# A two-layer hybrid decoder step: the last norm formed token by token, a copy moved from VectorE to ScalarE, and two pieces of weight splitting moved ahead

## What was changed

The diff, cut to its core. TensorE in the tail:

```diff
+            def token_sums(x, c, start, stop):
+
+                for q in range(2):
+                    t = c * HT + q * P
+                    nc.tensor.matmul(ps[:, 4, 2 * c + q:2 * c + q + 1], x[:, t:t + P], CC[:, C_ONE:C_ONE + 1],
+                                     start=start and c + q == 0, stop=stop, skip_group_check=True)
+                t = c * HT + 2 * P
+                return nc.tensor.matmul(ps[0:HT - 2 * P, 4, 4 + c:5 + c], x[:, t:t + HT - 2 * P], CC[:, C_ONE:C_ONE + 1],
+                                        start=False, stop=stop, skip_group_check=True)
...
             for c in range(2):
-                pe.wait_ge(half_evac2, c + 1)
-                pe.wait_ge(acc_ready, DEPTH * NH - 1)
-                nc.tensor.matmul(ps[:, 6 + c, 0:HT], ones, accu[:, c * HT:(c + 1) * HT], start=True, stop=False)
+                token_sums(accu, c, True, False)
+            pe.wait_ge(sq_ready, DEPTH * NH + KD - 1)
+            for c in range(2):
+                token_sums(ta[:, 0, :], c, False, False)
+            for c in range(2):
                 pe.wait_ge(half_sq, c + 1)
-                nc.tensor.matmul(ps[:, 6 + c, 0:HT], ones, ta[:, 1, c * HT:(c + 1) * HT], start=False, stop=True
-                                 ).then_inc(half_sum, 1)
+                token_sums(ta[:, 1, :], c, False, True).then_inc(half_sum, 1)
+            pe.wait_ge(half_rec, 1)
+            pe.wait_ge(half_evac2, 2)
...
+                    nc.tensor.matmul(ps[:, 6 + c, q * P:(q + 1) * P], R[:, 2 * c + q:2 * c + q + 1].broadcast_to([P, P]), ident,
+                                     start=True, stop=True)
```

ACT in plain blocks:

```diff
+            def plain_v(L, hid, n):
+
+                act.wait_ge(ta_ready, up_first(L, hid) + n + 1)
+                if n > 1:
+                    act.wait_ge(g_ready, up_first(L, hid) + n - 1)
+                A_(halves(tb[:, n % 2, :]), pair(4 * (n % 2) + 2), ACT.Copy, scale=-1.0).then_inc(evac, 1)
+
             def up_silu(L, hid, n):
+                if n < plain(L, hid):
+                    plain_v(L, hid, n)
                 act.wait_ge(ta_ready, up_first(L, hid) + n + 1)
```

ACT in `ffn` (DVE's `next_low` alike):

```diff
-                    if n == 0 and L and not hid:
-                        form_scaled(act, L, nj, hid, 3)
+                    if n == 0 and np > 1:
+                        if L:
+                            form_scaled(act, L, nj, hid, 3)
                         for q in range(2):
                             next_high(2, q)
```

ACT in the tail:

```diff
             gate_half(1)
+            A_(nlam[:, 0:1], eps, ACT.Sqrt)
             square_half(1)
-            root_half(0)
-            root_half(1)
+            act.wait_ge(half_sum, 2)
+            A_(R[:, 0:6], ps[:, 4, 0:6], ACT.Sqrt, scale=1.0 / D, bias=eps).then_inc(half_root, 1)
```

DVE in `ffn`:

```diff
-                    if n:
+                    if n and n == np == 1:
+                        up_low(L, nb, hid, n, 2)
+                        up_u(L, nb, hid, 0)
+                        up_sums(L, nb, hid, 2)
+                        up_g(L, hid, 0)
+                    elif n:
                         up_u(L, nb, hid, n - 1)
-                        up_v(L, hid, n - 1)
-                    if n >= np:
-                        up_low(L, nb, hid, n, 2)
-                    if n:
+                        if n > np:
+                            up_v(L, hid, n - 1)
+                        if n >= np:
+                            up_low(L, nb, hid, n, 2)
                         up_g(L, hid, n - 1)
```

DVE in the tail:

```diff
+            dve.wait_ge(half_root, 1)
+            V.reciprocal(R[:, 0:6], R[:, 0:6]).then_inc(half_rec, 1)
+            dve.wait_ge(half_r, 1)
             for m in range(KD):
-                V.scalar_tensor_tensor(out=yT[:, m, :], in0=X[:, m, :], scalar=gains[:, 64 + m:65 + m], in1=R[:, :],
+                V.scalar_tensor_tensor(out=halves(yT[:, m, :]), in0=halves(X[:, m, :]), scalar=gains[:, 64 + m:65 + m], in1=pair(6),
```

More of the change, by code:

```diff
@@ L1352, in _ @@
                 last.then_inc(half_product, 1)
-            for c in range(2):
-                pe.wait_ge(half_evac2, c + 1)
-                pe.wait_ge(acc_ready, DEPTH * NH - 1)
-                nc.tensor.matmul(ps[:, 6 + c, 0:HT], ones, accu[:, c * HT:(c + 1) * HT], start=True, stop=False)
-                pe.wait_ge(half_sq, c + 1)
-                nc.tensor.matmul(ps[:, 6 + c, 0:HT], ones, ta[:, 1, c * HT:(c + 1) * HT], start=False, stop=True
-                                 ).then_inc(half_sum, 1)
+            def token_sums(x, c, start, stop):
[6 more added lines that the diff above has]
+                                        start=False, stop=stop, skip_group_check=True)
+            pe.wait_ge(half_ones, 1)
+            pe.wait_ge(acc_ready, DEPTH * NH + KD - 2)
+            for c in range(2):
+                token_sums(accu, c, True, False)
[3 more added lines that the diff above has]
+            for c in range(2):
+                pe.wait_ge(half_sq, c + 1)
+                token_sums(ta[:, 1, :], c, False, True).then_inc(half_sum, 1)
+            pe.wait_ge(half_rec, 1)
+            pe.wait_ge(half_evac2, 2)
+            n4 = HT - 2 * P
+            for c in range(2):
+                for q in range(2):
+                    nc.tensor.matmul(ps[:, 6 + c, q * P:(q + 1) * P], R[:, 2 * c + q:2 * c + q + 1].broadcast_to([P, P]), ident,
+                                     start=True, stop=True)
+                last = nc.tensor.matmul(ps[:, 6 + c, 2 * P:HT], R[0:n4, 4 + c:5 + c].broadcast_to([n4, P]), CC[0:n4, C_ID:C_ID + n4],
+                                        start=True, stop=True)
+            last.then_inc(half_r, 1)
         def split_chunk_act(act, L, nj, m, par, ready):
@@ L2045, in up_v @@
                 v = halves(tb[:, n % 2, :])
-                if n < plain(L, hid):
-                    V.tensor_scalar(v, pair(4 * (n % 2) + 2), -1.0, None, ALU.mult).then_inc(evac, 1)
-                else:
-                    dve.wait_ge(up_copy, 4 * formed(L, hid, n) + 4)
-                    TT(v, pair(4 * (n % 2) + 2), v, ALU.add).then_inc(evac, 1)
+                dve.wait_ge(up_copy, 4 * formed(L, hid, n) + 4)
+                TT(v, pair(4 * (n % 2) + 2), v, ALU.add).then_inc(evac, 1)
             def up_g(L, hid, n):
@@ L2076, in ffn @@
                 for n in range(KF):
-                    if n:
+                    if n and n == np == 1:
[4 more added lines that the diff above has]
+                    elif n:
                         up_u(L, nb, hid, n - 1)
-                        up_v(L, hid, n - 1)
-                    if n >= np:
-                        up_low(L, nb, hid, n, 2)
-                    if n:
+                        if n > np:
+                            up_v(L, hid, n - 1)
+                        if n >= np:
+                            up_low(L, nb, hid, n, 2)
                         up_g(L, hid, n - 1)
-                    if np <= n + 1 < KF:
+                    if np <= n + 1 < KF and not n == np == 1:
                         up_sums(L, nb, hid, n + 1)
-                    if (n if L == 0 or hid else n > 1) or np == 1:
+                    if n > 1 or np == 1:
                         next_low(n + 1, 0)
@@ L2089, in ffn @@
                         form_low(dve, L, hid, 3)
-                    if (n if L == 0 or hid else n > 1) or np == 1:
+                    if n > 1 or np == 1:
                         next_low(n + 1, 1)
-                    if n == 0 and L and not hid:
-                        form_sums(dve, L, hid, 3)
+                    if n == 0 and np > 1:
+                        if L:
+                            form_sums(dve, L, hid, 3)
                         for q in range(2):
@@ L2685, in _ @@
                 TT(halves(pg[:, 1, 0, :]), pair(4), halves(R[:, :]), ALU.mult).then_inc(pg_ready, 1)
-                if L + 1 < DEPTH:
-                    square_sum(4)
+                if L + 1 == DEPTH:
+                    dve.drain()
+                    V.memset(ps[:, 4, 4:6], 1.0).then_inc(half_ones, 1)
+                square_sum(4)
                 dve.wait_ge(sg_ready, L + 1)
@@ L2715, in _ @@
                 TT(X[:, KD - 1, t], X[:, KD - 1, t], pg[:, 1, 1, t], ALU.add).then_inc(half_x, 1)
-            for c in range(2):
-                dve.wait_ge(half_root, c + 1)
-                V.reciprocal(R[:, c * HT:(c + 1) * HT], R[:, c * HT:(c + 1) * HT])
-            dve.drain()
+            dve.wait_ge(half_root, 1)
+            V.reciprocal(R[:, 0:6], R[:, 0:6]).then_inc(half_rec, 1)
+            dve.wait_ge(half_r, 1)
             for m in range(KD):
-                V.scalar_tensor_tensor(out=yT[:, m, :], in0=X[:, m, :], scalar=gains[:, 64 + m:65 + m], in1=R[:, :],
+                V.scalar_tensor_tensor(out=halves(yT[:, m, :]), in0=halves(X[:, m, :]), scalar=gains[:, 64 + m:65 + m], in1=pair(6),
                                        op0=ALU.mult, op1=ALU.mult).then_inc(y_ready, 1)
```

17 lines of the change are left out of this document (7 added, 10 removed).

## The computation

```python
h = rmsnorm(x, w['norm_ffn1']);  x = x + 0.5 * swiglu(h, w['ffn1_w1'], w['ffn1_w3'], w['ffn1_w2'])
h = rmsnorm(x, w['norm_mix']);   u = h @ w['w_in']        # gated DeltaNet and differential attention on u, caches
x = x + m @ w['w_o']                                      # m: their gated merge
h = rmsnorm(x, w['norm_ffn2']);  x = x + 0.5 * swiglu(h, w['ffn2_w1'], w['ffn2_w3'], w['ffn2_w2'])
gate = sigmoid(rmsnorm(x, w['norm_ple']) @ w['w_ple_gate']);  x = x + gate * (ple @ w['w_ple'])
```

## The kernel as it stood

| | |
|---|---|
| median of 3 runs | 2624.42 us (2621.94 to 2625.93) |
| the profiled execution | 2621.86 us, its span 2620.1 us |
| TensorE busy | 2579.9 us, 98% |
| DVE, ACT, POOL busy | 1804.8 (69%), 1186.3 (45%), 126.0 (5%) |
| granted clock of TensorE, mean | 0.995 |

### One profiled run, no edit

How to read it: one execution, slowest core, us unless ns; L and a number is a source line. 1 busy time by engine, 2 the same in 40 slices (tenths; PEclk the granted TensorE clock), 3 DMA queues, 4 the chain that set the end, 5 groups by cost and what they waited for, 6 DMA issues and landing times.

```text
span 2620.1 us, 54264 instructions
## 1 busy us (share of the span) xinstructions
PE 2579.9 (98%) x22942; PEld 2442.7 (93%) x22942; DVE 1804.8 (69%) x2386; ACT 1186.3 (45%) x1644; POOL 126.0 (5%) x62
## 2 busy tenths in 40 slices
PE   9999999999999999999999999999999999999997
PEld 8999999976699999999999999999657999999997
DVE  7987447655676799844799863658466668988446
ACT  6655224413663565532455542334236535655223
POOL 0000000331000000000000000013310000000000
PEclk9999999999999999999999999999999999999998
DMA  4223233278422233322233322322873222323221
GB/s 154 97 96 103 90 124 99 82 240 282 145 82 85 77 112 100 115 97 83 81 113 98 110 94 92 132 90 95 289 257 104 94 81 81 112 96 117 89 96 63
DMA packets 142127, 304.44 MB, mean 116 GB/s; under 512 B 14962, under 2 KB 25202, under 8 KB 141426
## 3 DMA queue, kind: packets, MB, share of 16 engines
q1 hardware_dynamic: 141938, 301.79, 34.9%
HBM read 290.30 MB, written 11.44 MB: 115 GB/s over the span
## 4 chain that ended last, share of the span: by engine, by line
PE 92%; DVE 4%; ACT 1%; DVEq 1%; issue 1%; DMA 0%; SPq 0%; ACTq 0%
PE ps L683 34%; PE ps L780 29%; PE ps L731 14%; PE ps L813 3%; PE ps L984 2%; PE ps L1076 1%; PE ps L1139 1%; PE ps L1124 1%; PE ps L861 1%; PE ps L1095 1%; PE ps L866 1%; PE ps L888 1%; PE ps L1293 1%; DVE ring L1993 1%; PE ps L1153 0%
## 5 line engine op out<-in xcount | busy, mean ns | idle before, releaser
L683 PE MATMUL ps<-Gh,ring 128*128 128x260 f32 x2816 | 454.0, 283 | 2.2 <-DVE ring L1993 2.2
L683 PEld LDWEIGHTS ps<-Gh,ring 128*128 128x128 f32 x2816 | 386.0, 188 | 3.0 <-DVE ring L1993 3.0
L731 PE MATMUL ps<-Hh,ring 128*128 128x260 f32 x2048 | 342.2, 286 | 0.1
L731 PEld LDWEIGHTS ps<-Hh,ring 128*128 128x128 f32 x2048 | 285.2, 188 | 4.4 <-issue 2.3
L683 PE MATMUL ps<-Gl,ring 128*128 128x260 f32 x1408 | 282.5, 282 | 0.0
L1465 ACT ACTIVATE ring<-raw 128x2048 fp32r<-128x2048 f32 (+1 forms) x72 | 134.4, 1866 | 227.0 <-PE ps L683 122.4
L1465 ACT ACTIVATE ring<-rawd 128x1408 fp32r<-128x1408 f32 x64 | 88.4, 1381 | 319.3 <-PE ps L683 314.5
L780 PE MATMUL ps<-HS,UHb 128*128 128x260 f32 x1248 | 228.4, 283 | 4.0 <-DVE ULb L1993 4.0
L780 PE MATMUL ps<-XR,UHa 128*128 128x260 f32 x1248 | 231.0, 282 | 0.0
L1993 DVE TENSOR_TENSOR ring<-rawd,ring 128x1408 fp32r<-128x1408 f32 x64 | 104.0, 1625 | 182.7 <-ACT ring L1465 182.7
L780 PE MATMUL ps<-HS,UHa 128*128 128x260 f32 x1248 | 228.3, 283 | 0.0
(11 more groups left out here) (354 smaller groups left out, 5428.8 us busy)
## 6 DMA issues: line engine op xcount, KB each, us to landing
wodd<-in_ffn_up SPq DMA_DIRECT2D x88, 512.0 KB, 4.8
rawd<-in_ffn_down SPq DMA_DIRECT2D x128, 352.0 KB, 3.4
weven<-in_ffn_up SPq DMA_DIRECT2D x80, 512.0 KB, 4.7
kb<-in_cache_k SPq DMA_DIRECT2D x128, 256.0 KB, 4.1
kb<-in_cache_v SPq DMA_DIRECT2D x128, 256.0 KB, 3.9
raw<-in_w_in SPq DMA_DIRECT2D x56, 512.0 KB, 4.6
raw<-in_w_gate SPq DMA_DIRECT2D x32, 512.0 KB, 4.7
raw<-in_w_ab SPq DMA_DIRECT2D x16, 512.0 KB, 4.3
```

The lines of the kernel that those rows point to most:

```text
L683: last = nc.tensor.matmul(ps[:, bank + 2 * m + c, 0:HT], w, x[:, k0 + k, c * HT:(c + 1) * HT], start=starts and k == 0 and n == 0, stop=st ...
L731: last = nc.tensor.matmul(ps[:, 2 * m + c, 0:HT], w, x[:, k, c * HT:(c + 1) * HT], start=k == 0 and t == 0, stop=k == KD - 1 and t == 2)
```

## Measured

The edit hardly moved the run time (+0.3%).

The changed kernel takes 2632.69 us (median of 10 runs, 2629.23 to 2635.62), the kernel before 2625.9 us over its 10 runs (2621.94 to 2628.21). The ratio is 1.003, with an interval from 1.0021 to 1.0039: slower by 5.5 to 10.2 us; the medians are 6.8 us apart. The prediction had 2630.5 in a range from 2624.5 to 2634.5, and slower as the likelier side.

A forecast was written before the change was run, and what follows sets the result against it. TensorE, busy 98% of the span, was taken to bound the kernel. Terms 2.2 + 0.9 + 0 + 1.65 - 3.0 = +1.75, +6.55 with three clock falls, less 0.5, gave 2624.42 + 6.05 = 2630.5 us, range 2624.5 to 2634.5.

The forecast's parts named there:

- 0a: First FFN of layer 0: waits of 2.3 (ULa) and 2.1 (HS) replace one of 2.07; +2.2 us, bounds 0 to +3.
- the four waits: TensorE's waits after the change: 2.3 and 2.1 in layer 0's first FFN, about 4.6 in each layer's second.
- 1a: First FFN of layer 1: v and table load ahead of the first Silu fit in DVE's slack; 0 us, at worst +0.5.
- 0b and 1b, the fifth product: Second FFN of layers 0 and 1: wait for ULb becomes a longer one for ACT's copies, product starts 2.55 later.
- Both causes: Second FFNs' fifth product: table load no longer hidden, and later even with it hidden (ULb ahead of u); 1.25 each.
- The seventh product's wait: Second FFNs: its wait for one more ACT copy goes, giving back 0.9, since that copy now comes first.
- The clock: TensorE falls to 1.2 GHz after waits; 1.6 us per fall, three falls likeliest (0.42), 0.9 each after the long waits.
- The tail: Last large product to output passes: small products and a hidden table load; -3.0 us (-3.4 to -2.1).
- The rival that the tail gains nothing: Tail: small products at low clock or hand-overs 0.3 dearer each; +9 with three falls, 2633.5 us; chance 0.09.
- The sum: Whole kernel: +1.75 without falls, +6.55 with three, less 0.5 for the median run: +6.05, 2630.5 us.
- The waits simply go: Rival, FFNs and tail: ACT keeps up, 2.1, 4.0 and 3.0 are gained; -9.1, 2615.3 us; chance 0.07.
- the clock holds: Rival: TensorE stays at 2.4 GHz after the waits; +1.75, 2626.2 us, not slower; chance 0.10 (none or one fall).

The follow-up runs named there:

- e9: Changed kernel with VectorE's old order in each layer's second FFN, u ahead of ULb, v still on ScalarE; 2627.54 us, ratio 1.0013.
- e3: Changed kernel with the first formed block's two copies out of PSUM ahead of v, table load and Silu in each layer's second FFN; 2625.94 us, ratio 1.0011.
- e1: Changed kernel plus a one-column Silu ahead of the first block's v on ScalarE, so the table load runs there; 2626.91 us, ratio 1.0011.
- e5: Changed kernel with v waiting only for its block's matmuls and three copies put early in each layer's second FFN; 2616.13 us, ratio 0.9968.
- e2: Changed kernel with v on ScalarE waiting only for its own block's matmuls, not for u; 2622.79 us, ratio 0.9992.
- e6: Changed kernel with v of plain blocks back on VectorE, behind u; 2623.52 us, ratio 0.9990.
- e4: Kernel before with the change's new tail alone; 2621.78 us, ratio 0.9988.
- e7: Kernel before with the new tail, plus a 260-column product behind each of its 18 one-column products; ratio 1.0006.

## Afterwards

### Why the prediction was right, and where its terms were off

The sign and the size came out, 2632.69 for 2630.5, and by the mechanism that was forecast. Point by point:

- **0a.** The wait of 2.07 went, and the waits forecast in its place, for ULa and for HS, came. The chain between was added up rightly: from u of the first block to the last piece of HS 42.2 were forecast (33.8 to 76.0), 42.07 came (34.02 to 76.09), and 42.1 in e9. What it was off in is the start, which differs between executions. In the profiled one TensorE began 0.85 later and had the low clock until about 15.7 (in before until about 12.6), so that the fourth block waited only 1.09 for ULa, and a fall came behind the second wait: 3.28 in all, for 2.2 and 1.6 for a fall. In e9, with the same 0a and a start like that of before, VectorE was free for the third block's halves at 27.12 and not at 27.94, u came at 32.86, the fourth block waited 2.07 where 2.3 was forecast, and the product that needs HS started at 75.00. In e3 and e9 the fall came after the first of the two waits and took most of the second with it (0.46 left in e9), and the stretch is 1.6 to 1.9 longer than in before. So a fall ahead of a second wait cost nothing there: the four waits were not independent.
- **1a.** 0 forecast, 0 measured (413.66 in both).
- **0b and 1b, the fifth product.** 2.55 later forecast; 0b: 925.17 - 915.75 = 9.42, less the 6.75 by which the mixer before it ended later (816.16 - 809.41), 2.67; 1b: 2.72. Both causes are shown by e1 and e9. The seventh product's wait went, as forecast.
- **The clock.** Three falls, the number held likeliest, and as sure after the long waits as forecast. Their price was the wrong term: 1.6 each, taken from a fall after a wait of 2. From the fifth product to the seventh it is 2.98 without a fall or a wait (914.34 to 917.32 in e5), 4.42 to 4.47 with a fall after waits of 2.7 to 3.3 (e1, e2, e6, e9), and 5.31 in 0b and 5.15 in 1b of the changed kernel, where the slow stretch is 7 us long: 2.3 and 2.2 instead of 1.4 to 1.5. So 0b and 1b came to 3.48 and 3.99 for 2.5 and 3.25.
- **The tail.** 3.0 forecast, 1.45 measured, outside the bounds given (2.1 to 3.4). The sums took 4.3 (2616.89 to 2621.2; 4.1 to 4.4 forecast), 0.4 of it from the low clock (3.9 in e1, where it fell behind them), root and reciprocal 0.6 (0.5), the table load was hidden, and the spreading 3.4, for 1.5 to 2.5: it ran at half clock. The rival that the tail gains nothing for that reason was half true; it should have been the forecast's own bound.
- **The sum.** +6.05 forecast; the four places give 9.3 in the profiled execution, and 7.6 with 0a as in e9 (1.6 + 3.5 + 4.0 - 1.45), where the times of the whole say 6.8 by the medians and 7.9 by the ratio. With a fall in each, 3.8 was forecast for 0a, 2.5 for 0b, 3.25 for 1b and -3.0 for the tail. So 0a was priced too dear, the falls after the long waits too cheap and the tail too well; that the total came so near is in part luck, since these errors have different signs.

*The waits simply go* fell with the first row of waits; *the clock holds* with the windows. What decided, the prediction had read from the order of the engines alone: the table load behind an instruction that waits (1.4 of the fifth product's wait, e1) and u behind ULb (1.7, e9).

### What to carry to other kernels

An instruction that moves to a less busy engine brings its own wait along and puts it in front of everything behind it there, an automatic table load included: look at what follows it in that engine's order, not at the engine's share. Moving the piece that is waited for is worth only the distance to the next late one, and that one is found in the same order listing: with v and three copies placed where their data is ready (e5), the same four parts gained 8.4 us (5.5 to 11.3) that as written cost 7.9 (5.5 to 10.2). For moves of a microsecond, compare stretches between two fixed products in the trace; the times of the whole differ by 4 us or more from run to run.

### What the runs showed of the hardware beyond that

TensorE's clock against the wait before it, over the up parts of the FFNs in all twelve profiles: after waits up to 1.41 us it never fell (the waits of 0.4 to 1.4 in the rows above); after waits of 1.94 to 2.07 it fell 10 times in 15, in the same code at the same place in one execution and not in the next; after the twelve waits of 2.22 to 4.69 it fell each time. The first matmul of 0a, behind the warm-up products, is not counted in this, and there the length of the wait does not decide: the clock was low after eight waits of 2.09 to 3.41, but stayed at full after 3.02 in e1 and 3.35 in e2 (and after 1.68 and 1.74 in e4 and e7). A fall put the products behind it off by 1.4 to 1.5 us after waits of 2.7 to 3.3 and by 2.2 to 2.3 after 4.6. What a fall costs in the end depends on what is late next: in the code of before, 0b takes 313.47 without and 314.1 with a fall, 0.6 more, since the seventh product's wait of 0.62 and what follows it swallow the rest.

The mixers' code was the same in all kernels, and yet each profile had one to four falls in them, at the low clock for about 3.5 us each, or for 7 (in the second mixer of the changed kernel). They come at only two places in each mixer, 380 to 383 and 450 to 454 us after the first down product of the FFN before it, and which of these fall differs from one execution to the next. Neither has a wait of 2 us: at the second place TensorE waited 1.44 shortly before, at the first the profile of the changed kernel shows no wait in the 25 us before the fall at 630. So a fall does not need a wait that the profile shows. All this is a large part of why runs of one kernel differ by 4 us and more: of the 83 runs of the kernel before beside the experiments, the 14 with a mean granted clock of 0.992 or less have a median span of 2625.9 us, the 13 with 0.996 or more 2618.4. No run here tells what decides it.
